# A diffusion backbone layer on 8 cores: table building, small loads and casts moved to other places

## The edit

The two calls of `outer` are cut into four halves that stand between the `mrow` calls of the modulation. The first casts wait for all 14 blocks and not for 12, and are three and not four; the later casts are renumbered, 13 stand in the scan and not 12, one is added to the end of the Fourier stage, and the output projection has 20 parts and not 24. The 32 small context loads are issued two to a tile during tiles 4 to 19 of the projection, into a buffer of their own with 32 partitions, and are transposed by 32 operations and not 128. Three rotation tables are loaded at the start of the scan. The scaled tile of the output projection has three buffers and not two. The zeroing goes from GpSimd's memset to ScalarE.

```diff
-                e.wait_ge(s_mrow, 12)
-                for k in range(4):
+                e.wait_ge(s_mrow, 14)
+                for k in range(3):
                     cast(e, k)
...
-                e.wait_ge(s_pe, 8)
-                for hf in range(2):
-                    st(e.tensor_copy(out=bias_x[:, hf * 512:(hf + 1) * 512], in_=PS(4 + hf)))
-                e.tensor_copy(out=bias_c, in_=PS(6)).then_inc(s_bn, 1)
-                mrow(9)
...
+                def outer(gh, dre, dim, wr, wi, Xre, Xim, neg_im=False):
+
+                    gs = slice(gh * 16, gh * 16 + 16)
+                    wrb = wr[:, gs, :].unsqueeze(3).to_broadcast([128, 16, 8, 16])
+                    wib = wi[:, gs, :].unsqueeze(3).to_broadcast([128, 16, 8, 16])
+                    xrb = Xre[:, gs, :].unsqueeze(2).to_broadcast([128, 16, 8, 16])
+                    xib = Xim[:, gs, :].unsqueeze(2).to_broadcast([128, 16, 8, 16])
+                    dr = dre[:, gs, :].rearrange("p g (s h) -> p g s h", s=8)
...
                 for b in range(3):
                     e.wait_ge(s_rst[b], 16 * len(range(b, 16, 3)))
-                outer(PhRe, PhIm, W["w2re"], W["w2im"], Bre, Bim)
+                phi_args = (PhRe, PhIm, W["w2re"], W["w2im"], Bre, Bim)
+                g2_args = (G2[:, :, 0, :], G2[:, :, 1, :], T["LKR"][:, :, 0:8], T["LKI"][:, :, 0:8], Cre, Cim)
+                mrow(7)
+                e.wait_ge(s_pe, 8)
+                for hf in range(2):
+                    st(e.tensor_copy(out=bias_x[:, hf * 512:(hf + 1) * 512], in_=PS(4 + hf)))
+                e.tensor_copy(out=bias_c, in_=PS(6)).then_inc(s_bn, 1)
+                outer(0, *phi_args)
+                mrow(8)
+                outer(1, *phi_args)
+                mrow(9)
+                outer(0, *g2_args, neg_im=True)
+                mrow(10)
+                outer(1, *g2_args, neg_im=True)
                 mrow(12)
                 e.wait_ge(s_pe, 10)
                 e.tensor_copy(out=modc[:, 16:32, :].rearrange("p j t -> p (j t)"), in_=PS(2, 32)).then_inc(s_bn, 1)
                 e.wait_ge(s_bn, 4)
                 for hf in range(2):
                     st(e.tensor_copy(out=g1_bc[:, hf * 512:(hf + 1) * 512], in_=PS(4 + hf)))
-                outer(G2[:, :, 0, :], G2[:, :, 1, :], T["LKR"][:, :, 0:8], T["LKI"][:, :, 0:8], Cre, Cim, neg_im=True)
...
-                for k in range(4, 9):
+                for k in range(3, 8):
...
+                    if ti == 4:
+                        e.wait_ge(s_zcst, 32)
+                    if 4 <= ti < 20:
+
+                        for n in (2 * (ti - 4), 2 * (ti - 4) + 1):
+                            j, c = n // 8, n % 8
+                            e.dma_start(out=Zc[n:n + 1].rearrange("p g (s h) -> p g s h", s=8),
+                                        in_=zc_r[c:c + 1, j * 8:(j + 1) * 8, :].rearrange("c s (g h) -> c g s h", g=32)).then_inc(s_zcl, 16)
                 e.wait_ge(s_are, 32)
                 e.wait_ge(s_aim, 32)
                 e.dma_start(out=a_w[31], in_=Asb[31 % 3]).then_inc(s_ast[31 % 3], 16)
-                e.wait_ge(s_zcst, 32)
-                for j in range(4):
-                    if j < 2:
-                        e.wait_ge(s_ut, 12 + 4 * j)
-                    else:
-                        e.wait_ge(s_cu, j - 1)
-                    for c in range(8):
-                        e.dma_start(out=Zs[j % 2][c:c + 1].rearrange("p g (s h) -> p g s h", s=8),
-                                    in_=zc_r[c:c + 1, j * 8:(j + 1) * 8, :].rearrange("c s (g h) -> c g s h", g=32)).then_inc(s_zcl[j % 2], 16)
...
-                for j in range(4):
-                    e.wait_ge(s_zcl[j % 2], 128 * (j // 2 + 1))
-                    for g in range(32):
-                        i = e.transpose(PSB(6)[:, j * 256 + g * 8:j * 256 + g * 8 + 8], Zs[j % 2][0:8, g, :], ident_b[0:8, 0:8])
-                    i.then_inc(s_cu, 1)
+                e.wait_ge(s_zcl, 512)
+                for g in range(32):
+                    i = e.transpose(PSB(6)[:, g * 32:(g + 1) * 32], Zc[0:32, g, :], ident_b[0:32, 0:32])
+                i.then_inc(s_cu, 1)
...
+                for q in range(3):
+                    e.dma_start(out=rot[q], in_=rot_scr[q]).then_inc(s_rot[q], 16)
                 for q in range(16):
-                    if q >= 3:
-                        e.wait_ge(s_p, 4 * (q - 2))
-                        e.wait_ge(s_m, 4 * (q - 2))
-                    e.dma_start(out=rot[q % 3], in_=rot_scr[q]).then_inc(s_rot[q % 3], 16)
                     if q >= 1:
                         e.wait_ge(s_wsc2, q)
                     e.dma_start(out=wst, in_=w_out_r[q // 2, q % 2]).then_inc(s_wld, 16)
+                    if q + 3 < 16:
+                        e.wait_ge(s_p, 4 * (q + 1))
+                        e.wait_ge(s_m, 4 * (q + 1))
+                        e.dma_start(out=rot[q % 3], in_=rot_scr[q + 3]).then_inc(s_rot[q % 3], 16)
...
-                    if q < 12:
-                        cast(e, 9 + q)
+                    if q < 13:
+                        cast(e, 8 + q)
...
+                e.wait_ge(s_F, 28)
+                cast(e, 21)
...
-        x1, xs2 = ring_of(3, [1024], F32), ring_of(2, [1024], BF16)
+        x1, xs2 = ring_of(3, [1024], F32), ring_of(3, [1024], BF16)
...
-                parts = [(k, i) for k in range(21, 27) for i in range(E_PARTS)]
+                parts = [(k, i) for k in range(22, 27) for i in range(E_PARTS)]
...
-                for b in range(4):
-                    e.memset(xg[b], 0.0).then_inc(s_zero, 1)
-                for b in range(NST):
-                    e.memset(wbuf[b], 0.0).then_inc(s_zero, 1)
                 for k in range(29, 32):
                     cast(e, k)
-                e.wait_ge(s_zero, 4 + NST)
                 for b in range(2):
                     e.wait_ge(s_cast[b], 16 * len(range(b, ncast[0], 2)))
 
             @block.scalar
             def _(e):
+                for b in range(1):
+                    e.activation(out=wbuf[b].rearrange("p (r c) -> p r c", c=128), in_=ident_b.unsqueeze(1).to_broadcast([128, 48, 128]), func=AF.Identity, scale=0.0).then_inc(s_zero, 1)
                 for n, (o, i_) in enumerate(((exg, exg), (exd, dd))):
                     e.wait_ge(s_rt_act, n + 1)
                     e.activation(out=o, in_=i_, func=AF.Exp).then_inc(s_rt_sv, 1)
+                for b in range(4):
+                    e.activation(out=xg[b].rearrange("p (r c) -> p r c", c=128), in_=ident_b.unsqueeze(1).to_broadcast([128, 8, 128]), func=AF.Identity, scale=0.0).then_inc(s_zero, 1)
+                for b in range(1, NST):
+                    e.activation(out=wbuf[b].rearrange("p (r c) -> p r c", c=128), in_=ident_b.unsqueeze(1).to_broadcast([128, 48, 128]), func=AF.Identity, scale=0.0).then_inc(s_zero, 1)
+                e.wait_ge(s_zero, 4 + NST)
```

More of the change, by code:

```diff
@@ L485, in _ @@
                 tt(T["LKI"], T["MAGP"], T["SINK"], ALU.mult)
-                mrow(7)
                 st(e.tensor_copy(out=rho, in_=T["MAGP"][:, :, NK - 1]))
@@ L515, in _ @@
                 tt(W["w2im"], W["t1"], W["t2"], ALU.add)
[L516 to L534, removed]
-                        else:
-                            tt(di, PH1, PH2, ALU.add)
@@ new lines, in outer @@
+                def outer(gh, dre, dim, wr, wi, Xre, Xim, neg_im=False):
[5 more added lines that the diff above has]
+                    dr = dre[:, gs, :].rearrange("p g (s h) -> p g s h", s=8)
+                    di = dim[:, gs, :].rearrange("p g (s h) -> p g s h", s=8)
+                    tt(PH1, wrb, xrb, ALU.mult)
+                    tt(PH2, wib, xib, ALU.mult)
+                    tt(dr, PH1, PH2, ALU.subtract)
+                    tt(PH1, wrb, xib, ALU.mult)
+                    tt(PH2, wib, xrb, ALU.mult)
+                    if neg_im:
+                        ts(PH1, PH1, -1.0, ALU.mult)
+                        tt(di, PH1, PH2, ALU.subtract)
+                    else:
+                        tt(di, PH1, PH2, ALU.add)
@@ L579, in build_nc @@
         zcb = ring_of(2, [512], BF16)
+        Zc = A.alloc([32, 128], BF16)
         stat = A.alloc([34, 4], F32)
@@ L584, in build_nc @@
         s_d1, s_zcst = sems("b_", "dft1 zcst")
-        s_zcl = [sem("b_zcl0"), sem("b_zcl1")]
+        s_zcl = sem("b_zcl")
         s_xt = [sem(f"b_xt{b}") for b in range(4)]
@@ L746, in _ @@
                 u_ev(3)
-                e.wait_ge(s_cu, 4)
-                e.activation(out=U[:, :, :, 0:8], in_=PSB(6).rearrange("p (j g c) -> p g j c", g=32, j=4), func=AF.Identity).then_inc(s_cuA, 1)
+                e.wait_ge(s_cu, 1)
+                e.activation(out=U[:, :, :, 0:8], in_=PSB(6).rearrange("p (g j c) -> p g j c", g=32, j=4), func=AF.Identity).then_inc(s_cuA, 1)
             @block.vector
@@ L803, in _ @@
                 e.wait_ge(s_cuA, 1)
-                e.tensor_copy(out=U[:, :, :, 136:144], in_=PSB(6).rearrange("p (j g c) -> p g j c", g=32, j=4)).then_inc(s_cuD, 1)
```

(17 more changed lines are left out.)

## The computation

```python
def mixer_inputs(h_stream, shift, scale, lp):
    h = modulate(rms_norm(h_stream, lp["norm1_g"]), shift, scale)
    z = h @ lp["w_in"]
    return to_lbgh(z[..., :D_S5]), z[..., D_S5:]
...
        sh1, sc1, g1, sh2, sc2, g2 = adaln(c, w_ada[layer], b_ada[layer])
        csh1, csc1, cg1, csh2, csc2, cg2 = adaln(c_ctx[None, :], w_ada[layer], b_ada[layer])
        u_c, v_c = mixer_inputs(ctx_h, csh1, csc1, lp)
        y_c, ctx_finals = s5_bidirectional(u_c, lp, ((zero, zero), (zero, zero)),
                                           need_output=not last)
        u_x, v_x = mixer_inputs(x, sh1, sc1, lp)
        y_x, _ = s5_bidirectional(u_x, lp, ctx_finals, need_output=True)
        x = x + g1 * mixer_output(y_x, u_x, v_x, lp)
        x = x + g2 * hmoe(modulate(rms_norm(x, lp["norm2_g"]), sh2, sc2), lp)
    return rms_norm(x, final_norm_g)
```

## Baseline

| | before |
|---|---|
| time, median of 3 | 1815.95 us (1808.31 to 1831.57) |
| the profiled execution | 1816.25 us, span 1814.7 us |
| TensorE busy | 1050.8 us (58%) |
| VectorE busy | 1073.5 us (59%) |
| ScalarE busy | 728.1 us (40%) |
| GpSimd busy | 463.2 us (26%) |
| DMA queue of GpSimd, share of 16 engines | 35.3% |
| DMA queue of SyncE, share of 16 engines | 31.5% |

### Profiler output for the unedited kernel

One profiled execution on the slowest core, in us unless ns is written; L12 is line 12 of the kernel. 1 busy time (PEld: TensorE's weight loads), 2 busy tenths in 40 slices (PEclk: granted clock), 3 DMA queues, 4 the chain that ended last, 5 costly groups with the idle time before them and its releaser, 6 DMA issues. The chain is left out here.

```text
span 1814.7 us, 25808 instructions; the slowest of 8 cores (1757.1 to 1814.7 us)
## 1 busy us (share of the span) xinstructions
PE 1050.8 (58%) x6812; PEld 524.2 (29%) x6915; DVE 1073.5 (59%) x1953; ACT 728.1 (40%) x1618; POOL 463.2 (26%) x491
## 2 busy tenths in 40 slices
PE   3568022879817555768578786024888888881000
PEld 1111011344404222335344443012444444440000
DVE  0575453445516656867355565982666666666786
ACT  0110002556527555856455444002555545552232
POOL 3000000110002222220112111804444544535563
PEclk9789566989958877989799999556999999996555
DMA  6658906996356777715299994438678658676984
GB/s 150 209 179 257 123 24 143 196 184 174 113 35 100 111 112 112 139 47 152 69 213 226 228 258 159 95 78 288 222 231 305 218 181 292 249 284 196 319 290 164
DMA packets 132494, 323.17 MB, mean 178 GB/s; under 512 B 33081, under 2 KB 55561, under 8 KB 126866
## 3 DMA queue, kind: packets, MB, share of 16 engines
q0 software_dynamic: 37104, 139.06, 35.3%
q1 hardware_dynamic: 90900, 178.01, 31.5%
q10 hardware_dynamic: 4352, 4.46, 0.7%
HBM read 397.97 MB, written 130.55 MB: 291 GB/s over the span
## 5 line engine op out<-in xcount | busy, mean ns | idle before, releaser
L1779 PE MATMUL ps<-arena 128*128 128x512 bf16 x730 | 180.0, 385 | 22.2 <-issue 21.2
L1820 ACT ACTIVATE arena<-ps,arena 128x128 bf16<-128x128 bf16 x384 | 144.2, 463 | 6.2 <-PE ps L1768 6.1
L211 POOL DMA_DIRECT2D wscr<-w_exp x75 | 40.9, 546 | 400.1 <-DMA wscr<-w_exp 160.9
L352 PE MATMUL ps<-arena 128*2 128x512 f32 x192 | 92.8, 643 | 86.6 <-DMA arena<-w_ada 76.8
L1708 POOL DMA_INDIRECT arena<-wscr,arena x96 | 95.5, 994 | 153.6 <-PE ps L1768 123.4
L1881 DVE TENSOR_TENSOR arena<-ps,arena 128x512 bf16<-128x512 f32 x192 | 123.1, 683 | 18.6 <-DMA o_scr<-arena 12.7
L1864 DVE TENSOR_SCALAR arena<-ps,arena 128x128 bf16<-128x128 bf16 x384 | 104.7, 333 | 30.3 <-PE ps L1768 25.5
L1716 POOL DMA_INDIRECT arena<-t_scr,arena x96 | 95.8, 998 | 92.7 <-issue 72.4
L1732 POOL DMA_INDIRECT arena<-o_scr,arena x64 | 89.4, 1398 | 87.5 <-DVE arena L1890 48.9
L1857 DVE TENSOR_TENSOR arena<-arena,ps 128x256 bf16<-128x256 f32 x96 | 40.4, 421 | 111.7 <-ACT arena L1828 76.0
L1797 PE MATMUL ps<-arena 128*128 128x512 bf16 x383 | 99.3, 381 | 8.8 <-DVE arena L1881 5.8
(11 more groups left out here) (257 smaller groups left out, 2513.3 us busy)
## 6 DMA issues: line engine op xcount, KB each, us to landing
arena<-x SPq DMA_DIRECT2D x64, 512.0 KB
wscr<-w_exp POOLq DMA_DIRECT2D x21, 1536.0 KB, 16.6
arena<-w_ada SPq DMA_DIRECT2D x12, 2048.0 KB, 10.7
o_scr<-arena SPq DMA_DIRECT2D x96, 256.0 KB
x_scr<-arena SPq DMA_DIRECT2D x32, 512.0 KB
arena<-x_scr SPq DMA_DIRECT2D x32, 512.0 KB, 8.7
y<-arena SPq DMA_DIRECT2D x32, 512.0 KB
wscr<-w_exp POOLq DMA_DIRECT2D x24, 384.0 KB, 11.8
```

Source lines behind the costliest of these rows:

```text
L352: i = e.matmul(PS(nrow % 2)[0:2, :], lhsT=scol[:, kc, :], rhs=wa[n % 2][:, kc, :], start=(kc == 0), stop=(kc == 7))
L1779: i = e.matmul(PS(2 + b), lhsT=xgT[b][:, kc, :], rhs=wbuf[k % NST][:, kc * 512:(kc + 1) * 512], start=(kc == 0), stop=(kc == 7))
L1820: i = e.activation(out=xgT[k % 2][:, kc, :], in_=PSB(k % 2)[:, kc * 128:(kc + 1) * 128], func=AF.Identity, scale=a2c[:, kc:kc + 1], bias=s ...
```

## A guess before measuring

The prediction saw removable idle time in three stretches, with DMA engines 0.91 busy in the projection and 1.00 in the output projection. It summed 58 + 37 - 25 - 10 + 8 + 8 = 76 us, giving 1,740 us, between 1,705 and 1,778.

## Timing with the edit

The kernel now needs 4.8% less time.

The changed kernel took 1721.91 us (median of 10 runs, 1715.96 to 1727.58) where the kernel before took 1810.28 us (median of 10 runs, 1801.06 to 1831.57). The ratio is 0.9519, with a 95% interval of 0.9494 to 0.9545: faster by 4.8%.

The account below looks back on a forecast made before the run.

Parts of the forecast that it names:

- six terms and a seventh put at nothing: Modulation 58 us, projection's end 37, minus 25 and 10 given back, scan 8, output projection 8; zeroing worth nothing.
- 58 us for the modulation: Modulation: VectorE's idle time goes, 44 + 8 us and some 6 us from smaller gaps.
- 25 us given back by the moved loads: Input projection: 8,192 packets of 32 bytes queue between the x loads on already busy DMA engines, costing 25 us.
- nothing for the zeroing: Zeroing of gather buffers: moved to ScalarE beside a VectorE chain, worth nothing.
- the condition: Modulation: 58 us holds only if the third cast, issued when the first has landed, does not hold the stage's end.
- its unlikely case: Third cast holds modulation's end 20 us and x loads starve for 90 us: about 1,795 us; within 2% had chance 0.06.
- 37 us gained at its end: Input projection's end: of about 42 us around the 32 small loads some 5 us stay, so 37 us go.
- 10 us by the displaced casts: Three casts that no longer hide in the modulation's idle end cost another 10 us.
- The feared case: Input projection: each tiny packet waits behind a cast's large one, x loads starve, costing 90 us.
- 8 us from the rotation tables: Scan: tables are waited for 25.5 us; issuing three at once saves perhaps 8 us.
- 8 us from one cast fewer and a third buffer: Output projection: DMA engines at 1.00; one of six casts leaves and a third buffer is added, saving 8 us.
- the two smaller terms: Scan, 8 us from loading rotation tables together; output projection, 8 us from one cast fewer and a third buffer.

## Afterwards

### Why the prediction was right in its sum and wrong in three of its terms

The forecast was 1,740 us, 76 us gained; 88 us were measured. It rested on six terms and a seventh put at nothing, and three of the seven missed by 19 us or more: 58 us for the modulation, 25 us given back by the moved loads, and nothing for the zeroing. The misses lay on both sides.

The main cause of the measured outcome is that three stretches in which the kernel computed nothing useful became shorter: 32.6 us in the modulation, 28.9 us in the input projection, 19.4 us in the routing, means of the 8 cores, 80.9 us of the 91.6 by which the spans fell. Putting the 32 small context loads back to the projection's end gave its 29 us back (217.4 to 246.8 us), and putting the zeroing back on GpSimd as memsets gave the routing's 19 back (83.2 to 103.0 us). In the modulation, moving the tables between the weight blocks shortened the stage by 26.9 us when done alone, and moving the casts behind the last block, three in place of four, by 43.6 us; together they brought only 32.6 us.

- *Modulation: 58 us from VectorE's idle time, provided that the third cast does not hold the stage's end.* The idle time of VectorE, 43.84 us at the last block, did go. But the condition failed. The stage came out 32.6 us shorter, as VectorE was done at 224.7 us and the next stage started at 257.5 on the slowest core. With no casts in the stage it ended 0.9 us after VectorE, at 223.9 us in the mean, 62 us shorter than before: the term was right for VectorE and wrong for the stage. The forecast priced a hold by the third cast at 20 us, but only in its unlikely case, and left it out of the sum. GpSimd issued that cast 18 us behind the first two, and the stage's end waited 25 us more for it to land. The tables between the blocks, which I took for the source of the gain, even lengthen the stage once the casts are behind the last block: with the tables built late it took 242.6 us, 11 us less, since they hold back the block for which the casts wait.
- *Projection: 37 us gained at its end, where 32 small loads kept TensorE idle.* Right: the tail fell from 41.9 to 6.7 us, 35 us.
- *Projection: 25 us given back by the moved loads and 10 us by the displaced casts.* Wrong in size, 35 us forecast. All that was given back was 6.3 us (204.4 to 210.7 us for the tiles), and of that about 3.1 us belong to the loads: with them put back at the end the tiles took 207.6 us. For the 10 us there was no cast to charge: the projection issues five casts before and after the change, and the modulation's three had landed before it began, since the stage's end waited for them. Only the run that moved these three casts into the projection made it longer by them, by 18.1 us. I took a DMA share of 0.91 to mean that each further packet costs its time. The share in the tiles that carry the loads is 0.88 with them. The feared case, 90 us because the loads of the latents starve behind small packets, did not come: ScalarE's waits for these loads rose from 61.1 to 70.5 us. The Trainium skill (DMA: Bandwidth & Descriptors, Queues, rings and completion order) says that each DMA engine takes turns between its queues packet by packet; no run here shows the turns themselves, only that the loads cost about 3.1 us.
- *Scan: 8 us from the rotation tables.* The waits for them, 25.5 us on the slowest core, are gone, but the stage is 2.6 us shorter, less than the 16 us by which cores differ. Waits for the `w_out` loads in the same queue stood in their place. In the mean of the cores the two waits together were 42.9 us before and 39.9 us after, all of it for `w_out`. No run changed the scan alone.
- *Output projection: 8 us from one cast fewer and a third buffer.* 4.2 us were measured, again less than the cores differ; neither part was tried alone.
- *Zeroing of the gather buffers on ScalarE: "beside a VectorE chain and is worth nothing".* Wrong by 19.4 us, and the trace of the kernel before had it: a copy of 1,024 float32 elements a partition with 19.79 us in the chain of VectorE, beside 31.04 us of memsets on GpSimd. I looked for waits, and a blocked operation counts as busy. The memsets do not slow every operation: multiplies and reductions beside them kept their length. Written as a multiply, the copy took 1.22 us, and the next tensor_scalar took 17.02 us in its place, so that the routing still took 100.4 us.

The sum came near by luck: 25 us too many in the modulation and 9 too many in the two smaller terms stand against 27 too few in the projection (29 gained, 37 - 35 forecast) and 19 too few in the routing: 76 - 25 - 9 + 27 + 19 is 88. The other 4 us of the 91.6 lie in stages that were given no term and are within what the cores differ.

### What to carry to other kernels

In this kernel a stage's end waited for the casts that GpSimd had in flight, not only for their issue, so background transfers belong where the stage still has long to run: the same three casts cost 29.7 us at the end of one stage and 18.1 us at the start of the next. Look for single operations that are far longer than others of their size, as a blocked operation stands in the profile as busy and in no list of waits; a long row of GpSimd memsets beside a VectorE chain is a place to look. And a busy share of the DMA engines is no price: small loads whose data is needed late went between tiles at a DMA share of 0.9 for about 3 us, where they took 33 us alone.

### What the runs showed of the hardware that was not expected

- A VectorE copy that met a row of GpSimd memsets waited for the whole row: it came in at 1151.41 us and ended at 1171.20 us, over the rest of one memset of 5.2 us and the next three. The Trainium skill (SBUF — State Buffer, SBUF: two separate sides) says that whichever of the two starts first holds the shared ports for its whole instruction. That the other did not get in between two memsets either is shown three times here, by 19.79, 19.77 and 17.02 us.
- The size did not matter: a tensor_scalar of 32 elements a partition waited 17.02 us, as the copy of 1,024 had waited for the rest of the same row.
- Casts with no other traffic, at most two in flight, kept the DMA engines 0.90 busy from 225 to 257 us while 115 GB/s moved. Busy time by window in the changed kernel (stretch, its length, busy time of the engines, granted clock, DMA share, GB/s):

```profile
225.00:257.00 32.00, 0.00 (x0) 0.00 (x0) 0.00 (x0) 0.00 (x0) 0.51 (x1) 0.51 0.90 115
```

In the output projection of the kernel before, a share of 1.00 went with 231 GB/s. A share near 1 was thus no measure of bytes.
